# The first expert's list, gather and turn by halves of its slots, and its first low weight parts made by GpSimd

### Which function is being tuned?

```python
def expert_choice_ffn(t, router, w1, w3, w2):
    bsz, n, dm = t.shape
    cap = max(1, EC_CAPACITY_FACTOR * n // N_EXPERTS)           # 256
    aff = jax.nn.softmax((t @ router).astype(jnp.float32), axis=-1)
    gate, idx = lax.top_k(jnp.swapaxes(aff, 1, 2), cap)
    xg = jax.vmap(lambda tb, ib: tb[ib])(t, idx)
    hid = jax.nn.silu(jnp.einsum("becd,edf->becf", xg, w1)) * jnp.einsum("becd,edf->becf", xg, w3)
    y = jnp.einsum("becf,efd->becd", hid, w2) * gate[..., None].astype(t.dtype)
    return jax.vmap(lambda yb, ib: jnp.zeros((n, dm), yb.dtype).at[ib.reshape(-1)].add(
        yb.reshape(-1, dm)))(y, idx)
```

### Which lines change?

Expert 0 no longer shares the path of the others. Its list of slots 0 to 127 goes to a bank of its own, is copied as soon as it is there, and starts an indirect gather with a semaphore of its own; slots 128 to 255 follow. The transposes go by (half of the slots, half of the width) instead of two blocks `k` for both halves of the slots, each into one bank of `ps_a` or `ps_b` (as yet unused), and the first two half pieces are multiplied slots 0 to 127 first; the transposes of the second half of the slots are placed behind the first 12 matmuls. The low parts of half pieces 0, 1 and 2 are made by GpSimd in the block `choice`, and the fourth weight piece is issued there too, ahead of the three row loads. `rows_before(e)` is the count of the gather semaphore once all experts before `e` are gathered.

```diff
@@ -1338,6 +1338,8 @@
     KH = 4
     RAW, RING = 3, 3
 
+    EARLY = RAW + 1
     def __init__(self, nc, d, io, ctx):
         sb = lambda n, s, t=F32: ctx.enter_context(nc.sbuf_tensor(n, s, t))
         sem = lambda n: ctx.enter_context(nc.semaphore(n))
@@ -1428,7 +1430,7 @@
 
         @block.sync
         def _(sp):
-            for n in range(stream.RAW):
+            for n in range(stream.EARLY):
                 stream.load(sp, 0, n)
             sp.dma_start(row_g2[:], scratch["mod"][0:1, 5 * d.D:6 * d.D].broadcast_to([P, d.D])).then_inc(row_loaded, 16)
             for row, src in (("row_g", "ln2_g"), ("row_b", "ln2_b")):
@@ -1454,6 +1456,8 @@
                                pattern=[[1, P]], channel_multiplier=-1).then_inc(made, 1)
             pool.iota(slots_i[:], [[1, d.CAP]], base=0, channel_multiplier=0).then_inc(iotas, 1)
             pool.iota(token_i[:], [[P, d.NT]], base=0, channel_multiplier=1).then_inc(iotas, 1)
+            for u in range(stream.RING):
+                stream.convert(pool, 0, u, "lo")
 
         @block.vector
         def _(dve):
@@ -1592,7 +1596,7 @@
         ps_t = [psum(f"ps_et{b}", [P, 2, d.CAP]) for b in range(TB)]
         ps_i = psum("ps_i", [P, BANK])
 
-        hot_first = sem("hot_first")
+        hot_first, half_gathered = sem("hot_first"), sem("half_gathered")
         hot, indexed, index_done = sem("hot"), sem("indexed"), sem("index_done")
         gathered, gate_done, scattered = sem("gathered"), sem("gate_done"), sem("scattered")
         index_kept = sem("index_kept")
@@ -1635,6 +1639,34 @@
 
         FILLS_X = range(2 * FC, FILLS)
 
+        FIRST = [(s, h) for s in range(NS) for h in range(2)]
+        KF = d.KD // 2
+        def rows_before(e):
+            return 16 * (NS * e - 1)
+        first_list = ps_t[0][:, 0, 0:1]
+        def first_bank(s, h):
+            return ps["AB"[s]][:, h, :].rearrange("p (k n) -> p k n", n=P)
+        def split_first(eng, part, kind):
+            s, h = part
+            n = FIRST.index(part)
+            hi, lo = (x[:, KF * h:KF * (h + 1), s * P:(s + 1) * P] for x in (xt_hi, xt_lo))
+            if kind == "hi":
+                eng.wait_ge(turned, n + 1)
+                eng.activation(hi, first_bank(s, h), ACT.Copy).then_inc(hi_done, 1)
+            else:
+                eng.wait_ge(hi_done, n + 1)
+                eng.tensor_tensor(lo, first_bank(s, h), hi.bitcast(F32), ALU.subtract).then_inc(lo_done, 1)
         def split_fill(eng, e, f, kind):
 
             n = FILLS * e + f + d.KD // 2
@@ -1669,7 +1701,7 @@
 
             def body(e, more):
                 for n in range(stream.PIECES):
-                    if not (isinstance(e, int) and e == 0 and n < stream.RAW):
+                    if not (isinstance(e, int) and e == 0 and n < stream.EARLY):
                         stream.load(sp, e, n)
                     for u in (2 * n, 2 * n + 1):
                         t = tile_at(e, u - 4)
@@ -1774,13 +1806,19 @@
                 for s in range(NS):
                     pool.indirect_dma_start(scratch["res"], bass.IndirectOffsetOnAxis(ap=index_out[s][:], axis=0),
                                             y[:, s, :], None, compute_op=ALU.add).then_inc(scattered, 16)
-            gather(0)
+            pool.wait_ge(hot_first, d.NT + 2)
+            pool.indirect_dma_start(xg[:, 0, :], None, scratch["tok"],
+                                    bass.IndirectOffsetOnAxis(ap=index[0][:], axis=0)).then_inc(half_gathered, 16)
+            pool.wait_ge(index_done, 1)
+            pool.indirect_dma_start(xg[:, 1, :], None, scratch["tok"],
+                                    bass.IndirectOffsetOnAxis(ap=index[1][:], axis=0)).then_inc(gathered, 16)
             run(pool, body)
 
         @block.scalar
         def _(act):
-            for f in FILLS_X:
-                split_fill(act, -1, f, "hi")
+            for part in FIRST:
+                split_first(act, part, "hi")
 
             def body(e, more):
                 for u in range(SUBS):
@@ -1813,7 +1851,7 @@
 
             def take_index(e):
                 dve.wait_ge(indexed, e + 1)
-                wait(dve, gathered, 16 * NS * e)
+                wait(dve, gathered, rows_before(e))
                 wait(dve, index_kept, e)
                 for s in range(NS):
                     last = dve.tensor_copy(index[s][:], ps_i[:, s:s + 1])
@@ -1861,20 +1899,19 @@
                 dve.tensor_scalar(one_hot[:, t, :], slots[:], slot_of[:, t, 0:1], None, ALU.is_equal).then_inc(hot_first, 1)
             dve.wait_ge(hot_first, d.NT)
             dve.sem_inc(hot, 1)
-            take_index(0)
-            for u in range(2):
-                convert(dve, 0, u, "lo")
-            for f in FILLS_X:
-                split_fill(dve, -1, f, "lo")
-            for u in range(2, RING):
-                convert(dve, 0, u, "lo")
+            dve.wait_ge(hot_first, d.NT + 1)
+            dve.tensor_copy(index[0][:], first_list).then_inc(hot_first, 1)
+            dve.wait_ge(indexed, 1)
+            dve.tensor_copy(index[1][:], ps_i[:, 1:2]).then_inc(index_done, 1)
+            for part in FIRST:
+                split_first(dve, part, "lo")
 
             def body(e, more):
                 for u in range(SUBS):
                     if u == 0:
                         if not isinstance(e, int) or e > 0:
                             weigh(e - 1, 1)
-                        dve.wait_ge(gathered, 16 * NS * (e + 1))
+                        dve.wait_ge(gathered, rows_before(e + 1))
                         wait(dve, y_done, 2 * NS * e)
                         dve.tensor_copy(gate[:], xg[:, :, bass.ds(d.D + e, 1)].rearrange("p s n -> p (s n)")).then_inc(gate_done, 1)
                     if u == 1 and more:
@@ -1948,7 +1985,7 @@
                 return last.then_inc(turned, 1)
 
             def turn_x(e, fills):
-                pe.wait_ge(gathered, 16 * NS * (e + 2))
+                pe.wait_ge(gathered, rows_before(e + 2))
                 for f in fills:
                     turn(e, f, lambda s, k: xg[:, s, (2 * (f - 2 * FC) + k) * P:(2 * (f - 2 * FC) + k + 1) * P])
 
@@ -1961,10 +1998,20 @@
                 for t in range(d.NT):
                     if s == 0 and t % 4 == 0:
                         pe.wait_ge(hot_first, t + 4)
-                    last = pe.matmul(ps_i[:, s:s + 1], one_hot[:, t, s * P:(s + 1) * P], token[:, t:t + 1],
-                                     start=(t == 0), stop=(t == d.NT - 1))
-            last.then_inc(indexed, 1)
-            turn_x(-1, FILLS_X)
+                    last = pe.matmul(ps_i[:, s:s + 1] if s else first_list, one_hot[:, t, s * P:(s + 1) * P],
+                                     token[:, t:t + 1], start=(t == 0), stop=(t == d.NT - 1))
+                last.then_inc(indexed if s else hot_first, 1)
+            def turn_first(part):
+                s, h = part
+                bank = first_bank(s, h)
+                for k in range(KF):
+                    last = pe.transpose(bank[:, k, :], xg[:, s, (KF * h + k) * P:(KF * h + k + 1) * P], const["ident"][:])
+                last.then_inc(turned, 1)
+            pe.wait_ge(half_gathered, 16)
+            for part in FIRST[:2]:
+                turn_first(part)
 
             def body(e, more):
                 for u in range(SUBS):
@@ -1980,7 +2027,7 @@
                     stop = u % 2 == 1 if u < 4 * FC else u % 4 == 3
                     if u < 4 * FC:
                         acc, hi, lo, k0 = ps["AB"[u // 2 % 2]], xt_hi, xt_lo, KH * (u % 2)
-                        if u < 2:
+                        if u < 2 and not (isinstance(e, int) and e == 0):
                             pe.wait_ge(lo_done, FILLS * e + d.KD // 4 * (u + 1))
                         if u == 0:
                             wait(pe, y_done, 2 * NS * (e - 1) + NS)
@@ -1998,9 +2045,16 @@
                     pe.wait_ge(w_hi_done, n + 1)
                     pe.wait_ge(w_lo_done, n + 1)
                     order = [(k, s) for k in range(KH) for s in range(NS)]
-                    if not more and u == SUBS - 1:
+                    begins = u < 2 and isinstance(e, int) and e == 0
+                    if not more and u == SUBS - 1 or begins:
                         order = [(k, s) for s in range(NS) for k in range(KH)]
                     for k, s in order:
+                            if begins and k == 0:
+                                if (u, s) == (0, 1):
+                                    pe.wait_ge(gathered, 16)
+                                    for part in FIRST[2:]:
+                                        turn_first(part)
+                                pe.wait_ge(lo_done, FIRST.index((s, u)) + 1)
                             rows = slice(s * P, (s + 1) * P)
                             for i, (x, w) in enumerate(((hi, w_hi), (hi, w_lo), (lo, w_hi))):
                                 last = pe.matmul(acc[:, s, :], x[:, k0 + k, rows], w[b][:, k, :],
```

### Where does the old version spend its time?

How to read it: one execution, slowest core, us unless ns; L and a number is a source line. 1 busy time by engine, 2 the same in 40 slices (tenths; PEclk the granted TensorE clock), 3 DMA queues, 4 the chain that set the end, 5 groups by cost and what they waited for, 6 DMA issues and landing times.

```text
span 3464.3 us, 47955 instructions
## 1 busy us (share of the span) xinstructions
PE 3313.5 (96%) x16936; PEld 2694.6 (78%) x16936; DVE 2050.6 (59%) x2412; ACT 1557.1 (45%) x2011; POOL 758.1 (22%) x653
## 2 busy tenths in 40 slices
PE   7999599999999589999999999999999999999996
PEld 4888478777777468888888888888888888888885
DVE  3667477777777655555555555555555555555766
ACT  3333376666666233434434444344344444343442
POOL 0222345555555200000000000000000000000656
PEclk9999799999999789999999999999999999999998
DMA  7455633333333355665655665656656556566783
GB/s 249 161 181 169 197 104 105 111 113 102 115 105 102 136 171 178 211 204 184 215 194 196 196 195 202 207 181 207 209 179 218 189 199 207 181 211 213 249 278 128
DMA packets 345320, 619.59 MB, mean 179 GB/s; under 512 B 18307, under 2 KB 113571, under 8 KB 343203
## 3 DMA queue, kind: packets, MB, share of 16 engines
q1 hardware_dynamic: 331012, 577.54, 49.3%
q0 software_dynamic: 10080, 36.97, 4.6%
q10 hardware_dynamic: 4160, 4.19, 0.4%
HBM read 544.59 MB, written 74.07 MB: 179 GB/s over the span
## 4 chain that ended last, share of the span: by engine, by line
PE 58%; DVE 2%; issue 2%; ACT 1%; POOL 1%; DMA 1%; POOLq 0%; ACTq 0%; DVEq 0%
PE ps_b L2006 28%; PE ps_a L2006 27%; PE ps_et L1947 2%; ACT w_hi L1374 1%; DVE w_lo L1377 1%; DVE hid L1887 1%; POOL rstd L1703 0%; PE ps_i L1937 0%; DVE stats L1834 0%; DMA xg<-tok_scr,index 0%; POOL tile L1709 0%; DMA spare<-res_scr,index_near 0%; POOL tile L1707 0%; POOL spare L1707 0%; POOL spare L1709 0%
## 5 line engine op out<-in xcount | busy, mean ns | idle before, releaser
L1377 DVE TENSOR_TENSOR w_lo<-raw,w_hi 128x2048 fp32r<-128x2048 f32 x384 | 898.3, 2340 | 957.7 <-ACT w_hi L1374 957.7
L1374 ACT ACTIVATE w_hi<-raw 128x2048 fp32r<-128x2048 f32 x384 | 735.8, 1916 | 1260.9 <-PE ps_a L2006 670.3
L1775 POOL DMA_INDIRECT res_scr<-y,index_out x30 | 68.2, 2272 | 1589.9 <-DVE y L1828 1471.7
L2006 PE MATMUL ps_b<-w_hi,xt_hi 128*128 128x512 f32 x1024 | 402.7, 393 | 0.0
L2006 PE MATMUL ps_a<-w_hi,xt_hi 128*128 128x512 f32 x1024 | 400.2, 391 | 0.1
L2006 PE MATMUL ps_b<-w_hi,xt_lo 128*128 128x512 f32 x1024 | 399.3, 390 | 0.0
L2006 PE MATMUL ps_b<-w_lo,xt_hi 128*128 128x512 f32 x1024 | 399.2, 390 | 0.0
L2006 PE MATMUL ps_a<-w_hi,xt_lo 128*128 128x512 f32 x1024 | 398.8, 389 | 0.0
L2006 PE MATMUL ps_a<-w_lo,xt_hi 128*128 128x512 f32 x1024 | 398.3, 389 | 0.0
L1077 DVE TENSOR_TENSOR pt_lo<-ps_pt,pt_hi 128x512 fp32r<-128x512 f32 x320 | 217.7, 685 | 112.7 <-ACT pt_hi L931 111.4
L924 ACT ACTIVATE prob<-ps_s,neg_max 128x641 f32<-128x641 f32 x256 | 202.9, 794 | 89.4 <-DVE neg_max L1063 88.4
(11 more groups left out here) (265 smaller groups left out, 6162.1 us busy)
## 6 DMA issues: line engine op xcount, KB each, us to landing
raw<-in_moe_w SPq DMA_DIRECT2D x192, 2048.0 KB, 8.0
k_in<-kt_scr SPq DMA_DIRECT2D x64, 384.0 KB, 4.1
first_ring<-in_ada_w SPq DMA_DIRECT2D x22, 1024.0 KB, 10.7
qt_scr<-first_ring SPq DMA_DIRECT2D x16, 1024.0 KB, 3.9
q_in<-qt_scr SPq DMA_DIRECT2D x64, 256.0 KB, 3.6
v_in<-v_scr SPq DMA_DIRECT2D x64, 192.0 KB, 3.4
kt_scr<-late SPq DMA_DIRECT2D x16, 512.0 KB, 4.1
xa_in<-in_x SPq DMA_DIRECT2D x16, 512.0 KB, 3.7
```

Source lines behind the costliest of these rows:

```text
L1374: eng.activation(self.w_hi[b][:], src, ACT.Copy).then_inc(self.w_hi_done, 1)
L1377: eng.tensor_tensor(self.w_lo[b][:], src, self.w_hi[b][:].bitcast(F32), ALU.subtract).then_inc(self.w_lo_done, 1)
L1775: pool.indirect_dma_start(scratch["res"], bass.IndirectOffsetOnAxis(ap=index_out[s][:], axis=0), y[:, s, :], None, compute_op=ALU.add).the ...
L2006: last = pe.matmul(acc[:, s, :], x[:, k0 + k, rows], w[b][:, k, :], start=(first and k == 0 and i == 0), stop=(stop and k == KH - 1 and i ...
```

### How fast was the old version?

| | |
|---|---|
| time, median of 3 (lowest, highest) | 3466.37 us (3466.09, 3466.57) |
| the profiled execution's own time | 3466.29 us |
| its span in the trace | 3464.3 us |
| TensorE busy | 3313.5 us, 96% of the span |
| VectorE, ScalarE, GpSimd busy | 59%, 45%, 22% |
| mean granted TensorE clock | 0.978 of full speed |
| granted clock, 1172 to 1232 us (search and first list) | 0.50 |
| granted clock, 1232 to 1236 us / 1236 to 1300 us | 0.64 / 1.00 |

### What happened to the run time?

The edit hardly moved the run time (+0.22%).

The changed kernel takes 3473.51 us in the median where the kernel before takes 3465.76 us beside it: 7.75 us more, a ratio of 1.0022 with the 95% interval 1.0015 to 1.0028. It is slower. The profiled execution took 3472.09 us by its own time, with a span of 3470.2 us and a mean granted clock of 0.977.

A forecast was written before the change was run, and what follows sets the result against it. TensorE, 96% busy, was taken to bound the kernel. A first product 7 us sooner, less 2 for a stall and 1.3 for the clock, gave about 4 us won: 3462.3 us, between 3459.0 and 3466.6.

The forecast's parts named there:

- GpSimd's low parts should cost nothing: Under the threshold search: three GpSimd operations of 2048 columns take some 14.5 us, 1183 to 1198, before it ends; cost nothing.
- The rival: In the search: GpSimd's long operations slow 13 VectorE steps by 0.6 us each, 8 us lost, about 3470.5 us; no separate chance.
- The gain: In the exposed stretch from list to first product: 7 - 2 - 1.3, about 4 us won.
- 7 us sooner: At expert 0's first product: it needs only the first half of the slots, so it starts near 1228.5, 7 us sooner.
- the uncovered split: Behind the first 12 matmuls: the second half's transposes and their uncovered split stall TensorE by about 2 us.
- the clock: In the first 12 matmuls: the clock, at 0.50 at first, makes them run mostly at half speed, another 1 to 2 us.
- The first gather: After the search: expert 0's first gather starts about 0.6 us sooner, at 1220.3, and lands at about 1226.
- The second gather: After the search: it takes 4.2 to 5.2 us instead of 8.58, from about 1222.9 to about 1228.
- The cause named for it, the weight load: During the second gather: a 2 MB weight load issued at 1224.34, in its middle, was linked to its 8.58 us.
- The path: From expert 0's first product on: matmuls almost without a gap, so time won or lost before it reaches the end undiminished.

### Why was the prediction wrong?

It said 3462.3 us, 4 us won; the change loses 7.75 us.

**The main cause.** GpSimd's three low parts, 4.50 us each, ran beside the threshold search and held VectorE's short instructions until they ended: three instructions on two columns took 4.56, 4.03 and 4.41 us where their like take 0.16 to 0.23, and the search took 45.16 us instead of 33.03. With the low parts given back to VectorE, the fourth weight load put back behind them and only the halves kept, the search took 33.0 us again and the kernel 3460.83 us, 5.4 faster than before. With only GpSimd's low parts and the early load, and no halves, the search took 44.7 us and the kernel was slower by 5.9 us. With everything in place but GpSimd's work cut into short pieces, the search took 36.4 us.

**The step that failed: "GpSimd's low parts should cost nothing."** It asked only whether GpSimd's work was done in time (14.5 us under a search of 33, and in fact 13.4 us, ended at 1195.5), not what it does to VectorE beside it. The search is a chain of some 1.1 us a step that goes to and fro between VectorE and TensorE, so a held instruction of VectorE delays all that follows. The term put at 0 was 12.1 us.

**It could have been read before the run.** Late in attention, in the trace of the kernel before, the same meeting stands in the timeline:

```profile
1151.14 2.39 POOL L879 TENSOR_TENSOR r_and_tt<-r_and_tt,row_rb 128x1024 f32<-128x1024 f32 x1
1151.19 2.89 DVE L1119 SCALAR_TENSOR_TENSOR prob<-xa_in,prob 128x512 f32<-128x512 f32 x1
...
1157.73 0.69 DVE L1119 SCALAR_TENSOR_TENSOR prob<-xa_in,prob 128x512 f32<-128x512 f32 x1
```

The same instruction takes 0.69 us alone and 2.89 us when it starts 0.05 us after one of GpSimd of 2.39: it waits for all of it and then runs.

The Trainium skill has this as a rule (SBUF — State Buffer, "Who interferes with whom"): VectorE and GpSimd share one pair of ports to SBUF, whichever instruction comes first has it until it ends and the other is blocked, and two kinds of VectorE's instructions ask for it: those with two inputs in SBUF, when GpSimd's instruction reads SBUF too, and those in a two-port mode, which `tensor_scalar` can enter but not the form that also writes its accumulator. The traces agree on which instructions are held. The `scalar_tensor_tensor` held for 4.56 us has both its two-column inputs in `option`, in SBUF (`ps_n` gives only its scalar); the `tensor_scalar` was held for 4.03 us; and the count with an accumulator took at most 0.480 us in all 30 steps. The order isn't borne out by the recorded starts in every case: the first one held is recorded 0.03 us before GpSimd's instruction (1182.09 against 1182.12); the other two are recorded behind theirs.

**The rival was named, with a wrong size.** It said that long GpSimd instructions slow VectorE's short ones, by 0.6 us for each of 13 steps, 8 us, and the time 3470.5. It was right in direction. It had no chance of its own: 4.1 us slower lies within the 0.2% that was given 0.86, and the 7.75 us measured lie in what was given 0.05, slower by over 6.9 us. But the loss isn't so much a step: it is nearly the whole of GpSimd's busy time, 12.1 of 13.4 us, as the search stands still for each long instruction. With the same work cut into 24 instructions of 0.72 us the loss was 3.4 us and the time 3464.38 us.

**The gain came out as forecast, in part by luck.** The sum was 7 us sooner, less 2 for the uncovered split, less 1.3 for the clock: about 4. Measured from the end of the search it is 3.9: the first product 8.7 us sooner, less 2.1 us without a product behind the first 12 matmuls, less 2.7 us for the clock (12 matmuls in 5.46 us against 2.79 at the later kernel pace of 11.17 / 48). The stall was sized right. The other two terms were each too small by about 1.5 us, and the errors cancel. The first gather started 12.7 us after the search where 13.2 was forecast, and landed in 4.4 us where 5.7 was (1220.3 to 1226); and all 12 matmuls ran at half speed, with a granted clock of 0.50 from 1238.4 to 1243.8 us. The second gather landed 5.2 us after its start, within the 4.2 to 5.2 forecast. The cause named for it, the weight load, was only one of two things that were gone from beside it: with the load 3.0 us behind its start and VectorE's low parts still there it took 6.1 us.

**The path held too.** It was said that whatever is won or lost before the first product reaches the end undiminished. The changed kernel is 7.69 us behind at the end of its first 48 matmuls and 7.68 us behind near 3170 us. The 5.9 us by which the two spans differ arise only behind that, in a stretch that the change doesn't touch.

**What the sum didn't say: the two parts of the change win the same microseconds.** From the end of the search to the end of the first 48 matmuls it is 39.6 us in the kernel before, 35.5 with the halves alone, 35.1 with the low parts and the load moved alone, and 35.7 with both. Once the gather runs undisturbed, starting on one half 4.3 us sooner (19.68 us after the search against 23.95) is more than paid back by 2.7 us of half clock and 2.1 us of stall.

### What carries over to other kernels?

Before idle GpSimd is given work beside a latency-bound chain of VectorE, list the VectorE instructions in that chain that have two SBUF inputs or a two-port form: each can wait out the whole GpSimd instruction, so the price is up to GpSimd's busy time, whatever the size of VectorE's own work. If the work must go there, cut it: pieces of 256 columns instead of 2048 brought the loss from 12.1 to 3.4 us. And when two parts of a change shorten the same exposed stretch, measure each alone; here each alone gives the whole 4 us of that stretch.

### What did the runs show of the hardware that was not expected?

- VectorE gets in between back-to-back instructions of GpSimd: it was released at the end of each of the three (1186.65, 1191.12 and 1195.56), and did not wait for all of them.
- The hold seems to go the other way too, from VectorE to GpSimd. GpSimd's instruction for an indirect gather takes 1.21 us (the first) and 0.94 us (the second) when VectorE is idle, and took 2.29 and 1.63 us in the kernel before and 1.62 us (the second) with the halves alone, each time beside VectorE's two-input subtraction of 2048 columns. Two copies of one column on GpSimd behind it took 1.56 us instead of 0.32. Whether that moved the landing apart from the weight load wasn't tried.
- Starting TensorE's first block sooner doesn't bring its full clock sooner by as much: 12 matmuls that followed eight transposes and a pause of about 0.6 us ran wholly at 0.50, while in the kernel before 16 transposes in a row went ahead, the clock was full from 1235 us on, and 48 matmuls took 11.17 us, 0.3 us over the 10.88 of later blocks. The full clock came about 25.5 us after the search instead of 27.8, 2.3 us sooner, where the first product came 8.7 us sooner (estimates from the granted clock of 0.75 over 1243.83 to 1244.50 and of 0.58 over 1234 to 1235).
